# Mixer B's value products over two column halves

## The chip, the cores and the metric

The kernel runs on 8 cores of one Trainium2 chip. Each core computes 256 of the 2048 output rows: four cores share one sequence of 1024 rows, and they exchange nothing. The metric is the device time of the slowest core in microseconds, the median of several runs.

## The reference

One encoder layer over two sequences of 1024 rows with 1024 features, all in f32. It normalises its input, projects it, runs two attention mixers on the projections, puts both through one output projection, and ends with a gated feed-forward block that has a width-3 convolution in it. Mixer B is the one that matters here: 8 heads, dense attention over all 1024 keys, values of width 64.

```python
def dense_attention(q, k, v):
    ...
    def one_block(qblk):
        sc = jnp.einsum('bqhd,bkhd->bhqk', qblk, k, preferred_element_type=jnp.float32) * scale
        p = jax.nn.softmax(sc, axis=-1)
        return jnp.einsum('bhqk,bkhd->bqhd', p.astype(v.dtype), v, preferred_element_type=jnp.float32)
```

## The kernel before

The kernel is written engine by engine: each engine has its own stream of instructions, and semaphores tie the streams together. TensorE's stream goes through the input projection (to about 170 us of the span), mixer A's attention (to about 226), the preparation of mixer B's queries, keys and values (to about 275), mixer B's attention (to about 332), the output projection (to about 360) and the feed-forward block.

A core has 256 rows of its own and one of each neighbour, so `NQ` is 258 query columns. Keys come in `NT` = 8 chunks of 128. Attention works on transposed scores: for a head and a chunk, `scores` multiplies 128 keys by 258 queries, and ScalarE takes the exponential into `prob[h % 2][:, c]`, 128 keys by 258 queries in f32. The row maximum of each query was found beforehand by `max_scores` and enters the scores through an extra row of the queries.

`pv` (L749 to L767) then sums over the keys: the stationary side of each product is `mx.values(h, c)`, 128 keys by 128 columns, of which 64 are the head's values and 64 are ones. The output, in `pv_bank(n)`, therefore holds the weighted values in one half of the partitions and the softmax denominator, repeated 64 times, in the other half. For an even head the values lie in the lower half, for an odd one in the upper; `v_b` stores, for two heads, values, ones, ones, values, so that `values` is one slice. ScalarE's `evict` copies the half with the values to `oh` and the half with the denominator to `dh`, and later `spread_den` moves the denominators to the other half by a product with a permutation.

These operands are plain f32. The score products and all large weight products use f32r operands, split into a high and a low part, and three products for each.

The order is written out in `attention`: while head h's scores are computed, the value products of head h - 1 run in three parts, chunks 0 to 2, 3 to 5 and 6 to 7 (`PV_CUTS = (3, 6)`), with score products and row maxima of other heads between them. Chunks 3 to 5 and 6 to 7 come together where no row maximum is left to put between. The last head's eight chunks follow right behind the attention, and behind them the first products of the output projection (`mix_slice`, L887), which wait for the normalised output of mixer A.

Of the kernel before, what the change touches and what calls it, by code (L numbers as in the profile page):

```python
# [35 lines left out]
NQ = OWN + 2  # L36
NT = S // P
NK = D // P
HEADS = 8
HA = 64  # L40
# [81 lines left out]
def encoder_kernel(nc: bass.Bass, xt, xr, xres, w_in, w_uq, w_uk, w_uv, w_o, w_up, w_down, small, g_lora, g_final,  # L122
                   conv_wb, ident, sel, cos_a, sin_a, cos_b, sin_b, logc_t, logc_q, out):
    with ExitStack() as ctx:
        BASE = 16512

        def place(name, shape, dt, kb):
            return nc.alloc_sbuf_tensor_at(name, shape, dt, offset=BASE + int(round(kb * 1024)))
# [59 lines left out]
        prob = [place(f"prob{i}", [P, NT, NQ], F32, R_P + 8.0625 * i) for i in range(2)]  # L188
# [72 lines left out]
        def bank(i):  # L261
            return pair[i // 2][:, HALF * (i % 2):HALF * (i % 2) + HALF]
# [127 lines left out]
        def pv_bank(n):  # L390
            return bank(LAST_PV_BANK) if n == NH - 1 else o_bank
# [269 lines left out]
        def _(pe):  # L661
# [41 lines left out]
            for i, (u, t) in enumerate(JOBS):  # L703
                n, b = UNITS[u][2], W_BUF[u]
# [4 lines left out]
                for part, (_, ks) in enumerate(w_parts(u)):  # L709
# [4 lines left out]
                    for k in range(NK)[ks]:  # L714
                        for m, (lhs, rhs) in enumerate(passes3(at_hi[:, k, tok], at_lo[:, k, tok], w_hi[b][:, k], w_lo[b][:, k])):
                            mm = pe.matmul(dst, lhs, rhs, start=(k == 0 and m == 0), stop=(k == NK - 1 and m == 2))  # L716
# [38 lines left out]
            def pv(mx, h, first, end):  # L755

                n = mx.n0 + h
                pe.wait_ge(s_p, n * CP + (end + 1) // 2)
                if first == 0 and n == NH - 1:

                    pe.wait_ge(s_mx, NH * NQT)
                elif first == 0 and n > 0:
                    pe.wait_ge(s_oev, n)
                for c in range(first, end):
                    mm = pe.matmul(pv_bank(n)[:, 0:NQ], mx.values(h, c), prob[h % 2][:, c], start=(c == 0), stop=(c == NT - 1))  # L765
                if end == NT:
                    mm.then_inc(s_pv, 1)  # L767

# [5 lines left out]
            def attention(mx):  # L774
                for h in range(HEADS):
                    def maximum(place):
                        if place < len(mx.maxima.get(h, ())):
                            max_scores(mx, *mx.maxima[h][place])

                    scores(mx, h, 0)  # L780
                    scores(mx, h, 1)

                    late = fin(h - 1) is not None
                    if h + 1 < HEADS and not late:
                        query_lo(mx, h + 1)
                    maximum(0)
                    if h:
                        pv(mx, h - 1, 0, PV_CUTS[0])
                    if h + 1 < HEADS and late:
                        query_lo(mx, h + 1)  # L790
                    if fin(h) is not None:
                        spread_den(mx, fin(h), mx.n0 + min(h + 2, HEADS))
                    scores(mx, h, 2)
                    maximum(1)
                    if mx is MixerB and h == 0:
                        pe.wait_ge(s_osq, 1)
                        pe.wait_ge(s_ql, mx.n0 + 2)
                        o_square_sums(0)
                    scores(mx, h, 3)
                    if h:  # L800
                        pv(mx, h - 1, *PV_CUTS)
                    maximum(2)
                    if h:
                        pv(mx, h - 1, PV_CUTS[1], NT)
# [35 lines left out]
            for i, (kind, a, half) in enumerate(PREP):  # L840
# [23 lines left out]
                if i in EARLY_B:  # L864
                    h, qt = EARLY_B[i]
# [808 lines left out]
```

## Time and profile before

| | us |
|---|---|
| median of 3 runs | 564.91 (563.95 to 565.12) |
| profiled execution, its own time | 565.68 |
| its span, slowest core | 563.9 |
| spans of the 8 cores | 560.1 to 563.9 |
| TensorE busy in the span | 524.4 |
| VectorE, ScalarE, GpSimd busy | 355.2, 288.7, 240.1 |

The profile names TensorE's matmuls PE and its weight loads PEld, VectorE DVE, ScalarE ACT and GpSimd POOL. A record's length is a latency: matmuls are pipelined, so the next one of a series starts before the one ahead has ended. What a record costs is read from the distance between starts. Where a row gathers several records (x6), its length goes from the first start to the last end. The rows further down come from these views: the busy shares; a table of stretches, whose columns are the stretch, its length, then for PE, PEld, DVE, ACT and POOL the busy time and number of records, then the granted clock of TensorE, the DMA share and GB/s; groups of one line and shape, with busy time, mean ns of one, and idle time ahead; the chain of waits that ended last, as start, length and what; and the timeline, as start, length, engine, line, operation and tiles.

### The profile page before, as it was taken

The page shows a single profiled execution, that of the slowest core. Times are in us where ns is not written, and L with a number is a line of the kernel's source. Part 1 is how long each engine was busy: PE and PEld are TensorE (multiplying, and loading weights), DVE is VectorE, ACT ScalarE, POOL GpSimd, SP SyncE. Part 2 cuts the span into 40 slices and gives each one's busy share as a digit, 9 for nine tenths or more (in the row PEclk, how much of TensorE's full clock was granted, in tenths as well). Part 3 has the DMA queues.
Part 4 walks back from the last instruction along what each step waited for, and adds up shares of the span by engine and source line. Part 5 has one row for each costly group of instructions (what it writes and reads, how often), then busy time and mean ns, then how long its engine had stood idle before and what let it go on. Part 6 is the DMA issues. An engine that isn't in the chain of part 4 may idle for free.

```text
span 563.9 us, 8831 instructions; the slowest of 8 cores (560.1 to 563.9 us)
## 1 busy us (share of the span) xinstructions
PE 524.4 (93%) x3506; PEld 488.4 (87%) x3506; DVE 355.2 (63%) x492; ACT 288.7 (51%) x519; POOL 240.1 (43%) x165
## 2 busy tenths in 40 slices
PE   1799999999999999869999989989999999999993
PEld 1799999999988888747899979979999999999992
DVE  3474562553347875848445348887787787787774
ACT  4588443371125545736345565575456456446454
POOL 1583442442011523400001241766766776776662
PEclk9899999999998999969999999999999999999997
DMA  8991404230101000620400278043545545445412
GB/s 225 322 268 56 150 0 149 77 90 7 72 23 74 1 1 0 102 52 0 150 1 1 75 220 267 1 163 136 187 155 221 178 158 224 165 173 223 150 38 75
DMA packets 14992, 65.26 MB, mean 116 GB/s; under 512 B 1757, under 2 KB 2525, under 8 KB 11239
## 3 DMA queue, kind: packets, MB, share of 16 engines
q1 hardware_dynamic: 14951, 64.69, 34.8%
q8 instruction: 28, 0.46, 0.3%
q14 instruction: 13, 0.11, 0.1%
HBM read 61.51 MB, written 1.05 MB: 111 GB/s over the span
## 4 chain that ended last, share of the span: by engine, by line
PE 86%; DVE 6%; ACT 2%; DMA 2%; issue 2%; SPq 1%; POOL 0%; ACTq 0%; DVEq 0%
PE pair L716 23%; PE pair L918 21%; PE pair L665 11%; PE pair L988 10%; PE pair L765 10%; PE pair L686 4%; PE pair L887 4%; DMA xtok<-in_xr 2%; PE pair L676 2%; DVE on L1539 1%; DVE qf L1467 1%; PE pair L700 1%; PE pair L739 1%; DVE y L1560 0%; SPq L408 0%
## 5 line engine op out<-in xcount | busy, mean ns | idle before, releaser
L716 PE MATMUL pair<-w_hi,at_hi 128*128 128x256 f32 (+1 forms) x328 | 100.5, 306 | 15.2 <-DVE w_lo L1311 11.7
L716 PE MATMUL pair<-w_hi,at_lo 128*128 128x256 f32 (+1 forms) x328 | 98.3, 300 | 0.0
L716 PE MATMUL pair<-w_lo,at_hi 128*128 128x256 f32 (+1 forms) x328 | 98.3, 300 | 0.0
L918 PE MATMUL pair<-xn_hi,wu_hi 128*128 128x258 f32 x336 | 95.4, 284 | 2.2 <-DVE wu_lo L1487 1.5
L918 PE MATMUL pair<-xn_hi,wu_lo 128*128 128x258 f32 x336 | 95.3, 284 | 0.0
L918 PE MATMUL pair<-xn_lo,wu_hi 128*128 128x258 f32 x336 | 94.9, 282 | 0.0
L621 POOL TENSOR_TENSOR wu_lo<-wu_st,wu_hi 128x1024 fp32r<-128x1024 f32 x22 | 74.3, 3375 | 48.1 <-ACT wu_hi L1229 48.1
L716 PEld LDWEIGHTS pair<-w_hi,at_hi 128*128 128x128 f32 x328 | 63.5, 193 | 16.2 <-issue 11.7
L1491 DVE TENSOR_TENSOR wd_lo<-wd_st,wd_hi 128x1024 fp32r<-128x1024 f32 x22 | 68.4, 3111 | 2.2 <-ACT wd_hi L1233 1.7
L918 PEld LDWEIGHTS pair<-xn_hi,wu_hi 128*128 128x128 f32 x336 | 63.5, 189 | 3.9 <-DVE wu_lo L1487 1.7
L918 PEld LDWEIGHTS pair<-xn_lo,wu_hi 128*128 128x128 f32 x336 | 63.6, 189 | 0.7
L716 PEld LDWEIGHTS pair<-w_lo,at_hi 128*128 128x128 f32 x328 | 63.4, 193 | 0.7
L716 PEld LDWEIGHTS pair<-w_hi,at_lo 128*128 128x128 f32 x328 | 63.4, 193 | 0.2
L918 PEld LDWEIGHTS pair<-xn_hi,wu_lo 128*128 128x128 f32 x336 | 63.4, 189 | 0.0
L1130 ACT ACTIVATE prob<-pair 128x516 f32<-128x516 f32 x64 | 37.7, 600 | 41.4 <-DVE pair L1407 22.4
L1290 ACT CAST hh<-hf 128x256 fp32r<-128x256 f32 x22 | 8.9, 407 | 79.7 <-POOL hf L651 79.7
L1379 DVE TENSOR_REDUCE qlo_b<-pair 128x1 f32<-128x1024 f32 (+1 forms) x24 | 29.2, 1218 | 30.5 <-PE pair L686 30.5
L1377 DVE CUSTOM_DVE_ANT_0 pair<-pair,log_q 128x1024 f32<-128x1024 f32 (+1 forms) x24 | 29.4, 1227 | 26.1 <-PE pair L686 26.1
L577 POOL TENSOR_TENSOR o_t<-oh,rden 128x258 f32<-128x258 f32 x8 | 6.0, 749 | 91.6 <-DVE rden L1417 91.5
L1229 ACT CAST wu_hi<-wu_st 128x2048 fp32r<-128x2048 f32 x22 | 41.8, 1903 | 0.0
L1550 DVE SCALAR_TENSOR_TENSOR conv<-pair,convt,conv 128x256 f32<-128x256 f32 x44 | 21.1, 480 | 31.5 <-ACT conv L1278 31.5
L651 POOL TENSOR_TENSOR hf<-conv,conv 128x256 f32<-128x256 f32 x22 | 35.9, 1630 | 3.4 <-ACT conv L1283 3.4
(220 smaller groups left out, 1286.1 us busy)
## 6 DMA issues: line engine op xcount, KB each, us to landing
wu_st<-in_w_up SPq DMA_DIRECT2D x22, 1024.0 KB, 5.7
wd_st<-in_w_down SPq DMA_DIRECT2D x22, 512.0 KB, 3.6
w_st<-in_w_in SPq DMA_DIRECT2D x12, 512.0 KB, 5.5
xst<-in_xt SPq DMA_DIRECT2D x8, 512.0 KB, 10.5
xtok<-in_xr SPq DMA_DIRECT2D x8, 512.0 KB, 7.0
wo_st<-in_w_o SPq DMA_DIRECT2D x4, 1024.0 KB, 8.0
w_st<-in_w_in SPq DMA_DIRECT2D x4, 416.0 KB, 8.2
kb_hi<-krt_hi SPq DMA_DIRECT2D x1, 1056.0 KB
```

Source lines behind the costliest of these rows:

```text
L621: pool.tensor_tensor(wu_lo[j % 3][:, 1], wu_st[j % 3][:, 1], wu_hi[j % 3][:, 1].bitcast(F32), ALU.subtract).then_inc(s_ulv, 1)
L651: pool.tensor_tensor(hf[e][:], conv[e][0][:], conv[e][1][:], ALU.mult).then_inc(s_h, 1)
L665: mm = pe.matmul(dst, lhs, rhs, start=(m == 0), stop=(m == n - 1))
L716: mm = pe.matmul(dst, lhs, rhs, start=(k == 0 and m == 0), stop=(k == NK - 1 and m == 2))
L765: mm = pe.matmul(pv_bank(n)[:, 0:NQ], mx.values(h, c), prob[h % 2][:, c], start=(c == 0), stop=(c == NT - 1))
L918: mm = pe.matmul(dst, lhs, rhs, start=(k == 0 and m == 0), stop=(k == NK - 1 and m == 2))
L988: mm = pe.matmul(pair[3 - tt][:, c], lhs, rhs, start=(j == 0 and m == 0), stop=(j == NF - 1 and m == 2))
L1130: act.activation(prob[h % 2][:, c], st_pair(i), ACT.Exp).then_inc(s_p, 1)
L1229: act.copy(wu_hi[j % 3][:], wu_st[j % 3][:]).then_inc(s_uh, 1)
L1377: dve.tensor_tensor_reduce(sc, sc, log_q2[:] if t == NQT - 1 else log_q[:, t], 1.0, -3e38, ALU.add, ALU.max, to).then_inc(s_mx, 1)
L1379: dve.tensor_reduce(to, sc, AXX, ALU.max).then_inc(s_mx, 1)
L1491: dve.tensor_tensor(wd_lo[j % 3][:], wd_st[j % 3][:], wd_hi[j % 3][:].bitcast(F32), ALU.subtract).then_inc(s_dl, 1)
```

## The change

In `pv`, mixer A's products stay as they are. For mixer B each product of a key chunk is issued as two: one over columns 0 to 63 of the stationary side into partitions 0 to 63 of the PSUM bank, and one over columns 64 to 127 into partitions 64 to 127. Both read the same 258 columns of probabilities. Each half has its own accumulation from chunk 0 to chunk 7, and the semaphore is raised by the last product, that of the upper half.

```diff
                 for c in range(first, end):
-                    mm = pe.matmul(pv_bank(n)[:, 0:NQ], mx.values(h, c), prob[h % 2][:, c], start=(c == 0), stop=(c == NT - 1))
+                    if mx is MixerA:
+                        mm = pe.matmul(pv_bank(n)[:, 0:NQ], mx.values(h, c), prob[h % 2][:, c], start=(c == 0), stop=(c == NT - 1))
+                        continue
+
+                    for side in range(2):
+                        cols = slice(side * HA, (side + 1) * HA)
+                        mm = pe.matmul(pv_bank(n)[cols, 0:NQ], mx.values(h, c)[:, cols], prob[h % 2][:, c], start=(c == 0), stop=(c == NT - 1))
                 if end == NT:
                     mm.then_inc(s_pv, 1)
```

Six lines are added, so lines behind L765 have numbers higher by 6 in the changed kernel. The order of everything else stays. TensorE's stream in mixer B's attention, around the last two of a head's three parts, reads in the kernel before (`prob` and `v_b` are the operands of the value products, `khl`, `kb` and `qb` those of scores and maxima):

```order
L665 MATMUL pair<-qlo_116,kb_hi 128x258
L765 MATMUL pair<-prob_106,v_b 128x258 x3
L686 MATMUL pair<-kb_hi,qb_hi 128x512 x2
L765 MATMUL pair<-prob_106,v_b 128x258 x2
L665 MATMUL pair<-qb_hi,kb_hi 128x258
```

and in the changed kernel:

```order
L665 MATMUL pair<-qlo_116,kb_hi 128x258
L771 MATMUL pair<-prob_106,v_b 64x258 x6
L686 MATMUL pair<-kb_hi,qb_hi 128x512 x2
L771 MATMUL pair<-prob_106,v_b 64x258 x4
L665 MATMUL pair<-qb_hi,kb_hi 128x258
```

Three products of 128 output partitions have become six of 64, and two have become four, at the same places between the same neighbours.

## Rows read from the trace of the kernel before

**Rows 1.** The page, busy us and share of each engine.

```profile
PE 524.4 (93%) x3506; PEld 488.4 (87%) x3506; DVE 355.2 (63%) x492; ACT 288.7 (51%) x519; POOL 240.1 (43%) x165
```

**Rows 2.** Table of stretches, most of mixer B's attention.

```profile
275.00:290.00 15.00, 15.00 (x91) 13.57 (x90) 7.17 (x6) 5.66 (x12) 0.00 (x0) 1.00 0.01 1
290.00:305.00 15.00, 15.00 (x94) 13.66 (x93) 8.17 (x9) 7.66 (x15) 0.74 (x1) 1.00 0.00 0
305.00:320.00 15.00, 15.00 (x94) 13.74 (x93) 6.78 (x7) 8.37 (x16) 5.31 (x2) 1.00 0.05 11
```

**Rows 3.** Groups by line and shape: value products; 2-row transposes.

```profile
L765 PE MATMUL pair<-prob,v_b 128*128 128x258 f32 x128 | 31.0, 380 | 0.0
...
L676 PE MATMUL pair<-idn,ktok 2*128 2x2 f32 x8 | 0.8, 202 | 0.0
```

**Rows 4.** Timeline, score products, then a stretch of value products; matmuls, then loads.

```profile
303.44 0.28 PE L665 MATMUL pair<-qb_hi,kb_lo 96*128 96x258 f32 x1
303.55 0.28 PE L665 MATMUL pair<-qlo,kb_hi 97*128 97x258 f32 x1
303.68 1.47 PE L765 MATMUL pair<-prob,v_b 128*128 128x258 f32 x6
...
303.44 0.19 PEld L665 LDWEIGHTS pair<-qlo,kb_hi 97*128 97x128 f32 x1
303.56 1.18 PEld L765 LDWEIGHTS pair<-prob,v_b 128*128 128x128 f32 x6
```

**Rows 5.** Chain of waits, mixer B's attention and behind it.

```profile
275.83 1.31 PE pair L765 x6
...
326.40 2.19 PE pair L765 x10
329.39 1.28 ACT L1209
...
331.30 1.78 DVE rinv L1482
...
334.79 3.46 PE pair L887 x18
```

**Rows 6.** Timeline, the last value products and the first product behind them.

```profile
326.24 5.83 PE L765 MATMUL pair<-prob,v_b 128*128 128x258 f32 x26
...
334.79 0.36 PE L887 MATMUL pair<-on_hi,wo_hi 128*128 128x258 f32 x1 [2.72 <-DVE on_lo L1423]
```

**Rows 7.** Timeline, transposes with a stationary side of 65 and 97 columns.

```profile
180.76 0.49 PE L700 MATMUL pair<-idn,qlo_a 128*65 128x128 f32 x3
...
301.43 0.49 PE L700 MATMUL pair<-idn,qlo_b 128*97 128x128 f32 x3
```

**Rows 8.** Timeline, a product and the four full-size transposes behind it; then their loads.

```profile
56.86 0.35 PE L716 MATMUL pair<-w_hi,at_lo 128*128 128x416 f32 x1
57.05 0.60 PE L676 MATMUL pair<-idn,ktok 128*128 128x128 f32 x4
...
56.87 0.55 PEld L676 LDWEIGHTS pair<-idn,ktok 128*128 128x128 f32 x4
```

**Rows 9.** Timeline, 2-row transposes between full-size products; matmuls, then loads.

```profile
108.63 0.28 PE L716 MATMUL pair<-w_hi,at_lo 128*128 128x256 f32 x1
108.84 0.41 PE L676 MATMUL pair<-idn,ktok 2*128 2x2 f32 x4
...
108.84 0.32 PEld L676 LDWEIGHTS pair<-idn,ktok 2*128 2x128 f32 x4
109.18 0.19 PEld L716 LDWEIGHTS pair<-w_hi,at_hi 128*128 128x128 f32 x1
109.28 0.19 PEld L716 LDWEIGHTS pair<-w_lo,at_hi 128*128 128x128 f32 x1
```

**Rows 10.** Table of stretches, the output projection's first products.

```profile
335.70:339.00 3.30, 3.30 (x16) 3.12 (x15) 0.13 (x1) 2.38 (x3) 0.00 (x0) 0.50 1.00 315
```

## The prediction

> **What bounds the kernel now.** First the page's busy shares: TensorE is busy for 93% of the span, VectorE for 63%, ScalarE for 51% [rows 1]. So the first question about any edit on TensorE is whether the stretch that it touches is one of the 7% in which that engine waits. The table by stretch answers it for mixer B's attention, which runs from about 275 to 332 us: in three stretches of 15 us TensorE is busy for 15.00 of 15.00, at a granted clock of 1.00 of 2.4 GHz, while VectorE has 6.8 to 8.2 us of work and ScalarE 5.7 to 8.4 [rows 2]. Next the groups by line: the value products of mixer B are 128 matmul records of 380 ns, with no idle time ahead of any of them [rows 3]. The program issues 64 such products (8 heads by 8 key chunks), so an f32 product is two records, each with a weight load of its own. The 380 ns are a latency, not a cost; the cost is the distance between two starts. The timeline gives it: six records fill 1.47 us, so the distance is (1.47 - 0.38) / 5 = 0.218 us, while the f32r products beside them, with as many moving columns, start 0.12 us apart (303.44, then 303.55) [rows 4]. Last the chain of waits. Between 275 and 329 us it holds 19 stretches of this line, 112 records in all (12 stretches of 6, 5 of 4 and 2 of 10, from the "x6" at 275.83 to the "x10" at 326.40), and nothing but TensorE work between them [rows 5]. The missing 16 records are the last head's: the chain leaves TensorE at 328.6 with head 6's last product, goes through ScalarE and VectorE (rms, rinv, on), and comes back at 334.79. The last head's products lie beside that detour, and TensorE then stands idle from 332.07 to 334.79, 2.72 us [rows 6].
>
> So a microsecond added to the first 112 records is a microsecond on the kernel. The last 16 have 2.7 us of cover.
>
> **What the change does to TensorE.** Nothing leaves, nothing changes place, no wait is added, no DMA or queue of another engine is touched. Each of the 64 products becomes two, over 64 columns each, with the same 258 moving columns of probabilities. At two records to an f32 product that is 256 records in place of 128, in the order left, left, right, right for each chunk. Four terms follow.
>
> *Streaming.* Does a narrower product stream faster? The trace says no: three transposes with a stationary side 65 wide take 0.49 us and three 97 wide take 0.49 [rows 7]; four of 128 take 0.60, one step of 0.11 more [rows 8]. Width is free; the moving columns set the distance. So a half product costs 0.218 us like a whole one, and the time depends on whether a left record and a right one may stream at once. No two records of the kernel before could, since they share all columns. Left and right here share neither array columns nor output partitions nor weights, only the moving operand, which is read for each anyway. The bounds are full overlap (0 for this term) and none (128 x 0.218 = 27.9 us). I take overlap, on the ground that nothing in the program ties the halves to each other; none is the second rival. The Trainium skill, "TensorEngine Tiling (Array Packing)", section Key Properties, says that tiles are independent and may load weights and multiply in parallel; no row of this kernel shows two at once.
>
> *Tail.* With overlap the order left, left, right, right lets the second left run beside the first right, and the second right beside the next chunk's first left. In the steady state a chunk still takes two steps of 0.218. But the first left and the last right stand alone, so a stretch of n chunks takes 2n + 1 steps, not 2n. 19 stretches x 0.218 = 4.1 us. (The last stretch counts through head 6's products, whose end releases ScalarE.)
>
> *Change of array shape.* The kernel before has one place with a narrower array: transposes with 2 rows, in which a 32-row part is addressed. Usually the weight load of a record starts when the matmul ahead of it starts: transposes of full size load at 56.87 after a matmul start at 56.86 [rows 8]. The 2-row ones load at 108.84 after a start at 108.63, 0.21 later and 0.07 before that matmul's end (108.63 + 0.28) [rows 9]. On the way back the load of the full array starts at 109.18, again 0.07 before the end of the last small one (108.84 + 0.41 = 109.25), and the next load, which marks the start of its matmul, comes 0.10 later, at 109.28 [rows 9]. So the engine drains when the shape changes. Column halves are a change of shape too; I take the same price. Going in: load at 0.21, the load of 64 columns 0.05 (half of 0.10, an estimate), less the usual 0.12: 0.14 us. Coming out, behind an f32 record of 0.38: 0.38 - 0.07 + 0.10 - 0.218 = 0.19 us. 19 entries make 2.7 us; 18 exits make 3.4, as the last falls into the idle 2.7. Bounds: nothing, if column halves need no drain, and 7.0 if the 64-column load takes the full 0.10. The Trainium skill, "TensorEngine Tiling (Array Packing)", Key Properties, says that a change of tiling mode, as opposed to a change of tile, drains the engine; the rows agree on the first, and for the second no run here shows a case.
>
> *Loads inside a stretch.* Every load of the trace starts with the matmul ahead of it, never earlier: at 303.44 for the f32r products, and the six f32 loads follow the same rule [rows 4]. If that holds for halves, the first right can start only a load (0.05) after the second left, and the next left a load after the second right. That is 2n - 1 waits of 0.05 in a stretch of n chunks. For the 56 chunks on the chain: 112 - 19 = 93 waits, 4.7 us. Bounds: 0, if a load for the free half goes ahead, and 9.3 us at 0.10 a load. I keep 4.7, since it is what the rows show.
>
> **Sum.** 4.1 + 2.7 + 3.4 + 4.7 = 14.9 us. The profiled execution took 565.68 us (span 563.9); the median of the three runs is 564.91, so its terms carry over within 0.2%. 564.9 + 14.9 = **579.8 us**.
>
> **Rivals.**
> Loads go ahead. If the load of a free half does not wait for the matmul in front of it, the 4.7 us go and the time is 575.1 us. For: the halves hold separate weights. Against: no load in the trace does it [rows 4]; but none there had a free half to go to. The Trainium skill's page "TensorE: Matmul & The Clock Gate", section Measured speedup vs the span model, gives some 4 ns from one tile's start to the next, which is this rival; an estimate by that page would put 93 x 0.004 = 0.4 us in place of 4.7, and no run here shows it.
>
> No overlap. Left and right stream one after the other. 112 x 0.218 = 24.4 us on the chain. The last head's 16 more take 3.5 us and an exit of 0.41; its last record, which started at 332.07 - 0.38 = 331.7, would start at 335.2 and the next line at 335.6, 0.8 us past 334.79 [rows 6]. With the shape changes: 24.4 + 0.8 + 2.7 + 3.4 = 31.3. One thing comes back: after the 2.72 us of idle the engine runs from 335.70 to 339.00 at a granted clock of 0.50, which is 1.2 GHz: 16 records in 3.30 us, where 14 at 0.12 and two f32 ones at 0.218 would take 2.1 [rows 10]. Without the idle stretch those 1.2 us may go: 564.9 + 30.1 = 595.0 us. For: every pair of records in this trace is one behind the other, and both halves read the same operand. Against: nothing they write or hold is shared.
>
> Not slower. This needs the half products to be cheap, one by one: with 6.1 us of shape changes, 256 records must start less than (27.9 - 6.1) / 256 = 0.085 us apart. At 0.07, the distance of the 2-row transposes ((0.41 - 0.20) / 3) [rows 3, 9], it would be 17.9 + 6.1 - 27.9 = -3.9 us, 561 us. Against it stand the rows in which width is free [rows 7, 8].
>
> The change does not do what it says: if the two halves were run as one instruction again, 564.9 us. The built program holds 128 separate products, so hardly.
>
> **How the numbers follow.** Overlap with loads in order 0.36, overlap with loads ahead 0.25, no overlap 0.31, something dearer still (a drain between left and right, over 600 us) 0.04, as before 0.02, faster 0.02. The first is the likeliest, so 579.8. The range reaches down to overlap with cheap shape changes (564.9 + 4.1 + 3 = 572) and up over no overlap with its dearer entries (595.0 + 3 = 598). Left out are about 0.08 below and 0.08 above. A measurement of this kernel can tell about 0.2% from no change: faster by more 0.02, within it 0.02, slower 0.96.
>
> **What would show it.** In the profile of the changed kernel the value line has 256 records with 64 columns. A 3-chunk stretch, 1.47 us from first start to last end now, would last 6 x 0.218 + 5 x 0.05 + 0.38 = 1.94 us under my forecast, with starts in pairs 0.05 apart; 1.69 us with loads ahead and the starts of a pair almost together; 11 x 0.218 + 0.38 = 2.78 us with no overlap and even distances. Shape changes show as a first load 0.07 us before the end of the matmul ahead, where now it starts with it. The share of the chain on the value line grows by the sum, and every other stretch keeps its length. If records of 64 columns are closer than 0.11 us to the next of the same half, the streaming term is wrong; if first loads start with the matmul ahead, the shape term is.

## The result and the profile after

| | before | after |
|---|---|---|
| median, us | 565.12 | 573.28 |
| profiled execution, its own time | 565.68 | 573.61 |
| its span, slowest core | 563.9 | 571.8 |
| spans of the 8 cores | 560.1 to 563.9 | 565.2 to 571.8 |

The ratio is 1.0136, with a 95% interval from 1.0114 to 1.0159: slower by some 7.7 us. (In some executions of either kernel the cores of a die run longer at a lower clock. Those are left out of every ratio here, so a median can lie a little off it.)

The page of the changed kernel: busy us by engine, then the share of the chain by line.

```profile
PE 532.1 (93%) x3634; PEld 481.9 (84%) x3634; DVE 355.5 (62%) x492; ACT 289.2 (51%) x519; POOL 240.3 (42%) x165
...
PE pair L716 23%; PE pair L924 21%; PE pair L665 11%; PE pair L994 10%; PE pair L766 5%; PE pair L771 5%; PE pair L686 4%; PE pair L893 4%; DMA xtok<-in_xr 2%; PE pair L676 2%; DVE on L1545 1%; PE pair L700 1%; DVE qf L1473 1%; PE pair L739 1%; DVE at_lo L1322 0%
```

TensorE has 128 records more than in [rows 1] and is busy for 7.7 us more. Its weight loads are 128 more too, and busy for 6.5 us less (481.9 against 488.4). The other engines are within 0.5 us of what they were. The groups by line and shape, as in [rows 3]:

```profile
L771 PE MATMUL pair<-prob,v_b 128*64 128x258 f32 x256 | 32.1, 388 | 0.0
...
L771 PEld LDWEIGHTS pair<-prob,v_b 128*64 128x64 f32 x256 | 16.6, 136 | 11.6 <-issue 2.2 <-ACT prob L1136 1.5
```

256 records of 64 columns, as the program says, and each about as long as a whole one was (388 ns, where [rows 3] has 380). Yet twice as many of them are busy for 32.1 us where 128 were for 31.0. So they lie on top of one another. The table of stretches, as in [rows 2]:

```profile
276.00:291.00 15.00, 15.00 (x110) 10.63 (x111) 6.11 (x5) 6.02 (x13) 0.00 (x0) 1.00 0.00 1
291.00:306.00 15.00, 15.00 (x107) 10.06 (x105) 7.58 (x8) 6.28 (x12) 0.74 (x1) 1.00 0.00 1
306.00:321.00 15.00, 15.00 (x108) 10.34 (x106) 6.84 (x8) 5.73 (x12) 4.56 (x1) 1.00 0.00 0
```

TensorE is still the bound, never idle in these rows, at the full clock. The chain of waits, as in [rows 5]:

```profile
277.60 1.46 PE pair L771 x12
...
309.02 1.46 PE pair L771 x12
310.48 0.67 PE pair L686 x2
311.15 1.02 PE pair L771 x8
...
317.41 0.47 PE pair L686 x2
...
334.32 2.35 PE pair L771 x20
...
339.37 1.78 DVE rinv L1488
...
342.87 3.83 PE pair L893 x18
```

The same 19 stretches stand on it (12 of x12, 5 of x8, 2 of x20). From the first one's start to the last one's end it is 334.32 + 2.35 - 277.60 = 59.07 us, where before it was 326.40 + 2.19 - 275.83 = 52.76 [rows 5]: 6.3 us more. A three-chunk stretch takes 1.46 where it took 1.31, and the two L686 products behind it take 0.67, where the same two behind a score product take 0.47. So each stretch pays 0.15 us at its start and 0.20 at its end, and nothing in between.

What a stretch looks like inside stands in the timeline, for matmuls and then loads, at the place of [rows 4]:

```profile
308.63 0.28 PE L665 MATMUL pair<-qb_hi,kb_lo 96*128 96x258 f32 x1
308.74 0.28 PE L665 MATMUL pair<-qlo,kb_hi 97*128 97x258 f32 x1
308.95 1.53 PE L771 MATMUL pair<-prob,v_b 128*64 128x258 f32 x12
310.41 0.74 PE L686 MATMUL pair<-kb_hi,qb_hi 96*128 96x512 f32 x2
...
308.63 0.19 PEld L665 LDWEIGHTS pair<-qlo,kb_hi 97*128 97x128 f32 x1
308.95 1.07 PEld L771 LDWEIGHTS pair<-prob,v_b 128*64 128x64 f32 x12
310.41 0.30 PEld L686 LDWEIGHTS pair<-kb_hi,qb_hi 96*128 96x128 f32 x2 [0.39 <-issue]
```

Twelve records take 1.53 us, where six took 1.47. The first load starts at 308.95, 0.07 before the end of the product ahead (308.74 + 0.28 = 309.02); before it started with that product's start. On the way out the load of L686 starts at 310.41, 0.07 before the end of the last value product (308.95 + 1.53 = 310.48).

To see the records one by one, the window on the same timeline is closed at 308.958, at 308.965, at 309.226 and at 309.235; xN counts the records that have started by then:

```profile
308.95 0.43 PE L771 MATMUL pair<-prob,v_b 128*64 128x258 f32 x1
308.95 0.44 PE L771 MATMUL pair<-prob,v_b 128*64 128x258 f32 x2
308.95 0.65 PE L771 MATMUL pair<-prob,v_b 128*64 128x258 f32 x3
308.95 0.66 PE L771 MATMUL pair<-prob,v_b 128*64 128x258 f32 x4
```

The records start in pairs. By the trace's nanoseconds the twelve starts are at 308.955 and .962, 309.223 and .230, 309.441 and .447, and so on to 310.097 and 310.104: 7 ns inside a pair, 0.217 us from pair to pair. Two records of one half cannot be 7 ns apart (the third experiment has them 0.217 apart), so a pair is a left and a right one (the trace does not name the half of a record; it is told from these distances). But the program's order is left, left, right, right, each f32 product being two records. The first right record starts ahead of the second left one.

The last product's cover is as it was: TensorE idles 2.73 us (2.72 in [rows 6]) before the output projection, and then runs below full clock for a while, 0.66 here where [rows 10] had 0.50:

```profile
342.87 0.55 PE L893 MATMUL pair<-on_hi,wo_hi 128*128 128x258 f32 x1 [2.73 <-DVE on_lo L1429]
...
343.80:347.10 3.30, 3.30 (x20) 3.24 (x19) 0.11 (x1) 2.36 (x3) 0.00 (x0) 0.66 1.00 325
```

**Stages of all eight cores.** One length is used from here on: the attention stage, from the start of the first score product that reads `kb_lo` (at 266.5 us in the profile before, some 9 us ahead of the first value product) to the start of the last product that reads `v_b`, taken from the trace of each core. Beside it stands the time from there to the start of the first `on_hi` product; it holds the 0.38 us of the last value record, so an idle time of 2.72 us stands there as 3.10. Medians of the 8 cores; the stage differs by at most 0.15 us among the cores of one kernel.

| kernel | stage, us | from there to `on_hi`, us |
|---|---|---|
| before | 65.12 | 3.10 |
| changed | 71.44 | 3.11 |
| e1, all left, then all right | 78.81 | 2.54 |
| e2, halves on other chunks | 71.47 | 3.12 |
| e3, one half twice | 99.14 | 0.31 |
| e8, first chunk of a part only | 73.08 | 2.40 |
| e4, mixer A too | 71.45 | 3.11 |
| e5, one stretch for a head, whole | 70.09 | 3.10 |
| e6, one stretch for a head, halves | 72.07 | 3.11 |
| e7, two chunks at once | 58.08 | 4.86 |
| e11, the changed kernel again | 71.45 | 3.11 |

The change adds 6.32 us to this stage on every core. The slowest cores differ by 7.9 us of span. Of the other 1.6, 1.8 lie ahead of the stage, where the cores of the changed kernel differ among themselves by 6.2 us, and behind it 0.2 are won back. Where they might come from is taken up at e11.

### The profile page after: what moved, and what is told of

It is laid out like the page before. It is cut to its first block, busy times and chain, and to the rows that moved or that the text cites. A ratio compares the mean times of both kernels' runs of the same rounds, so it can differ in the third digit from the quotient of the medians.

```text
span 571.8 us, 9087 instructions; the slowest of 8 cores (565.2 to 571.8 us)
## 1 busy us (share of the span) xinstructions
PE 532.1 (93%) x3634; PEld 481.9 (84%) x3634; DVE 355.5 (62%) x492; ACT 289.2 (51%) x519; POOL 240.3 (42%) x165
## 4 chain that ended last, share of the span: by engine, by line
PE 87%; DVE 6%; ACT 2%; DMA 2%; issue 2%; SPq 1%; POOL 0%; ACTq 0%; DVEq 0%
PE pair L716 23%; PE pair L924 21%; PE pair L665 11%; PE pair L994 10%; PE pair L766 5%; PE pair L771 5%; PE pair L686 4%; PE pair L893 4%; DMA xtok<-in_xr 2%; PE pair L676 2%; DVE on L1545 1%; PE pair L700 1%; DVE qf L1473 1%; PE pair L739 1%; DVE at_lo L1322 0%
```

## The experiments

The theory after the result: halves overlap wholly whatever the order, and the whole price is the change of shape, 0.14 us into a stretch and 0.20 out of it. Rivals: overlap depends on the order of issue or on a shared moving operand; the price goes with the number of records. The edits of e1 to e4 and e8 are shown against the changed kernel. The one of e5 and e6 is made to the kernel before and to the changed one, that of e7 is shown against e6, and that of e9 against the kernel before. All are cut to the lines that matter.

**e1. All left products of a part, then all right ones.**

```diff
-for c in range(first, end):
-    for side in range(2):
+for side in range(2):
+    for c in range(first, end):
```

> Within each stretch all products of the left half are issued first, then all of the right half. In the trace of the changed kernel the records start in pairs 7 ns apart, although the program issues left, left, right, right. Theory A: each half takes its own next record, whatever stands between them in the program; then nothing changes: the time from the first score product of mixer B to the last value product stays at 71.4 us (65.1 before the change) and a stretch of 3 chunks at 1.15 us from its first to its last start. Rival: TensorE starts matmuls in the order of the program and only looks past one record; then the left records of a stretch stream alone before the right ones, up to 12 steps of 0.217 in place of 6 for 3 chunks, and the stage grows to some 95 us, the time to about 595.

578.48 us, beside 565.18 for the kernel before; stage 78.81, between the two. The timeline of a part of three chunks, what follows it, and a part of two chunks:

```profile
317.96 2.01 PE L771 MATMUL pair<-prob,v_b 128*64 128x258 f32 x12
319.90 0.70 PE L739 MATMUL pair<-dh,selt 128*128 128x258 f32 x2
...
325.05 1.10 PE L771 MATMUL pair<-prob,v_b 128*64 128x258 f32 x8
```

The part of two chunks takes what it takes in the changed kernel; the part of three takes 2.01 in place of 1.53. Its starts, in us behind the first, sorted into two rows of 0.217 steps:

```
left   0     0.268 0.486 0.708 0.924 1.141
right              0.492 0.761 0.978 1.200 1.417 1.633
```

The right row begins with the third left record, when three left ones that stand ahead of it in the program have not started. In the two-chunk part four left records stand ahead; there the first right one starts 13 ns behind the first left, again past three. So a record goes ahead of up to three unstarted ones of the other half, no more: the second record of the product under way and one whole product. The first of the last head's two parts, with eight left records ahead, bears it out: there the right row begins 5 ns behind the fifth left record. "Whatever the order" falls in that form; for the order left, left, right, right, which needs a reach of one, it holds. A three-chunk part costs 1.633 - 1.149 = 0.48 us more than in the changed kernel; the 14 of heads 0 to 6 make 6.8 of the 7.4 us by which the stage is longer.

**e2. The right half takes the part's chunks in reverse**, so that the two halves mostly do not read the same probabilities.

```diff
+k = end - 1 - i if side else c
-mm = pe.matmul(pv_bank(n)[cols, 0:NQ], mx.values(h, c)[:, cols], prob[h % 2][:, c], ...)
+mm = pe.matmul(pv_bank(n)[cols, 0:NQ], mx.values(h, k)[:, cols], prob[h % 2][:, k], ...)
```

> The right half takes the chunks of each stretch in the opposite order, so that left and right mostly read different columns of probabilities at the same moment; the sums are the same. Theory A: the halves overlap whatever they read; the stage stays at 71.4 us and the time at about 571. Rival: they overlap only because both read the same moving columns at the same time; then all but the middle chunks of a stretch run one after the other, and the stage grows by up to 4 steps of 0.217 for each stretch of 3 chunks, some 15 to 20 us in all (587 or more).

571.67 us; stage 71.47, as in the changed kernel (71.44). The overlap does not need a common moving operand.

**e3. Both products into the same half.**

```diff
-mm = pe.matmul(pv_bank(n)[cols, 0:NQ], ...
+mm = pe.matmul(pv_bank(n)[0:HA, 0:NQ], ...
```

> Both products of a chunk go into the same lower half (the values and the ones are added up there, the upper half is left as it was, so the attention of mixer B is not computed). As many records of 64 columns as in the changed kernel, but no second half to overlap with. Theory A: the records start evenly 0.217 us apart; the stage to the last value product is 65.1 + 128 x 0.217 + 6.3 = 99.2 us; the wait of 3.1 us behind it falls below 0.5; the time is 565.1 + 27.8 + 6.3 - 2.7 - 1.2 = 595. Rival: a 64-column record alone is cheaper than a full one, 0.11 us; then the stage is about 71 us as in the changed kernel, and the pairs there show nothing of overlap.

596.32 us; stage 99.14. Timeline, a part of three chunks and one of two:

```profile
319.73 2.83 PE L771 MATMUL pair<-prob,v_b 128*64 128x258 f32 x12
...
323.15 1.95 PE L771 MATMUL pair<-prob,v_b 128*64 128x258 f32 x8
```

This kernel leaves mixer B's attention uncomputed. Twelve records in one half take 2.83 us against 1.53 in two, with starts 0.217 apart. This is the price of no overlap, and it shows that the overlap comes from the two halves: a narrow product alone is no cheaper than a wide one.

**e8. Halves for the first chunk of a part only; the other chunks whole.**

```diff
-if mx is MixerA:
+if mx is MixerA or c != first:
```

> Only the first chunk of each call is issued as two halves, the others as one product over all 128 columns. The array changes its shape as often as in the changed kernel (21 times in and 21 times out ahead of the last head), but there are 42 more records ahead of the last head in place of 112. Theory B (the cost is the drain at each change of shape, 0.14 going in and 0.20 coming out): the stage is 65.1 + 21 x 0.34 = 72.3 us or a little more, the time about 571 to 573. Rival (the cost goes with the number of additional records and loads): 6.3 x 42 / 112 = 2.4 us, a stage of 67.5 us, 567.5.

572.53 us; stage 73.08, above the changed kernel's 71.44 though 82 records fewer are issued. Timeline, a part of three chunks and what follows it (L766 issues the whole products here):

```profile
318.03 0.66 PE L771 MATMUL pair<-prob,v_b 128*64 128x258 f32 x4
318.62 1.14 PE L766 MATMUL pair<-prob,v_b 128*128 128x258 f32 x4
319.41 0.82 PE L686 MATMUL pair<-kb_hi,qb_hi 96*128 96x512 f32 x2
```

There are now 23 ways in and 23 out in the stage. At 0.34 for a way in and out (0.142 + 0.195, worked out below) that is 65.12 + 7.8 = 72.9. The price goes with the changes of shape, not with the records; the rival's 67.5 is far off.

**e4. Mixer A's products in halves too.**

```diff
-if mx is MixerA:
-    mm = pe.matmul(pv_bank(n)[:, 0:NQ], mx.values(h, c), ...)
-    continue
```

> Mixer A's value products are issued as two halves as well. They stand in 19 stretches like those of mixer B. Theory B (0.14 us for each change into the half shape, 0.20 for each change back, nothing else): mixer A's stage grows by 19 x 0.34 = 6.4 us, mixer B's stays at 71.4, the time is 565.1 + 6.3 + 6.4 = 577.8 us. Rival (the cost of mixer B is special to it, or hidden in mixer A behind VectorE's masks): mixer A's stage grows by less than 2 us, 571 to 573 us.

Ratio 1.0217 (1.0191 to 1.0243), 576.7 and 577.6 us. The price comes a second time, at another place of the program: mixer B's stage is 71.45, and the one from mixer A's first value product to mixer B's first score goes from a median of 93.12 to 98.37, 5.3 us where 6.4 were expected. Where the missing 1.1 us went was not looked into.

**e5 and e6. A head's eight chunks in one stretch**, whole in e5 and in halves in e6, so that the chain holds 7 ways into such stretches and not 19.

```diff
-if h:
+if h and mx is MixerA:
...
-pv(mx, h - 1, *PV_CUTS)
+pv(mx, h - 1, *(PV_CUTS if mx is MixerA else (0, NT)))
```

> The kernel before, with a head's eight chunks of mixer B in one stretch in place of three; products over 128 columns. It is the base for the next run. The same work in another order: the stage to the last value product stays at 65.1 us if TensorE waits for nothing new, and is longer by what the scores then wait for ScalarE; 565 to 570 us.

> The changed kernel with a head's eight chunks in one stretch: as many half products as in the changed kernel, but 7 stretches in place of 19. Theory B: against the run with whole products in one stretch the stage to the last value product is longer by 7 x 0.14 + 6 x 0.20 = 2.2 us, a third of 6.3. Rival (the cost goes with the number of records): 6.3 us again.

Ratio 1.0117 (1.0092 to 1.0143) for e5 and 1.0120 (1.0095 to 1.0145) for e6. The order itself costs 5.0 us (stage 70.09 against 65.12), but between the two the halves now add 1.98, not 6.32. The whole times, 0.2 us apart with intervals of some 2.9 us, can't tell the two kernels apart; the reading rests on the stage. The chain of waits of e5, first and last stretch on it:

```profile
277.53 3.49 PE pair L765 x16
...
328.98 3.50 PE pair L765 x16
```

and of e6:

```profile
279.94 3.64 PE pair L771 x32
...
333.27 3.66 PE pair L771 x32
```

A stretch of 32 half records is 0.15 us longer than one of 16 whole ones: one way in, whatever the length. Seven ways in and six out make 7 x 0.142 + 6 x 0.195 = 2.2 (the two prices are worked out below).

**e7. Halves that share the work:** values without ones (`own` is the 64 columns with the head's values), one product for each chunk, even chunks in the left half, odd ones in the right, order as in e6.

```diff
-cols = slice(side * HA, (side + 1) * HA)
-mm = pe.matmul(pv_bank(n)[cols, 0:NQ], mx.values(h, c)[:, cols], ...)
+cols = slice(c % 2 * HA, (c % 2 + 1) * HA)
+mm = pe.matmul(pv_bank(n)[cols, 0:NQ], mx.values(h, c)[:, own], ...)
```

> One stretch for a head, and each chunk is multiplied once, with its 64 values only: even chunks in the lower half, odd ones in the upper. The ones, so the denominators, and the sum of the two halves are left out. Theory A': the halves overlap with unlike moving columns as well, so a head takes 8 steps of 0.217 in place of 16: the stage is that of whole products in one stretch, less 64 x 0.217 = 13.9, plus 2.2 for the changes of shape, some 53 us, unless ScalarE's exponentials then set the pace (4 x 0.6 a head, so hardly); the time some 553 us. Rival: the halves gain nothing with unlike work; the stage is that of the run with halves in one stretch, about 67 us.

Ratio 0.9911 (0.9884 to 0.9937), 559.3 and 560.5 us. The stage is 58.08, 13.99 below e6; the expectation had the same step, but from a base of 65, where the order of e5 and e6 starts from 70 and more. Chain of waits, the first stretch:

```profile
277.50 1.89 PE pair L771 x16
```

1.89 in place of 3.64: half the time for half the records, though the two halves now hold different keys and read different probabilities. This is what column halves are good for, but the softmax denominators and the sum of the two halves are missing.

**e11. The changed kernel once more**, for the remainder of 1.6 us.

> The changed kernel once more, to tell how much of its 8.2 us stands apart from the 6.3 us by which mixer B's stage is longer on every core. Theory B alone: the same 6.3 us in the stage, and a time 6.3 us above the kernel before, 571.4, with a ratio of 1.011. If there is a second cost outside of the stage, the ratio stays at 1.0136 or above and the stage behind the idle stretch (the output projection, 24.9 to 27.1 us by core) is longer than before on most cores again.

Ratio 1.0142 (1.0121 to 1.0162); stage 71.45. The lower end is 6.8 us, so something above the stage's 6.3 is there. Averaged over all executions of the two kernels, the mean of the eight cores goes from 560.6 to 567.7 us (7.1 more) and the slowest core from 562.8 to 570.5 (7.7 more). The later stages do not show the 0.8 reliably: the first products of the output projection take 24.9 to 26.4 us in the kernel before and 24.9 to 27.1 in the changed one, by how long the half clock lasts behind the idle time, with medians of 25.4 before, 26.2 in the changed kernel and 25.6 in e11. Ahead of the stage, where the program was not changed, the medians of the cores are 264.8 before, 265.2 in the changed kernel and 265.7 in e11. The other profiles lean the same way, with 265.0 to 266.2 in e1, e2, e3, e6 and e8, which have more value records, and 264.0 to 264.5 in e5, e7 and e12, which have no more than before; but e9, with no more, has 265.8 (cores 4 to 7), and cores of one kernel lie up to 8 us apart there. No run tests it, so it stays open.

**e9 and e12. Complete kernels on the lines of e7**, with the denominators from sums of the probabilities over the chunks on VectorE: in e9 chunk pair by chunk pair, in e12 with one reduction for each head. A product with ones then spreads the sums over the partitions, and GpSimd adds the two halves.

```diff
+dve.tensor_tensor(psum2[:], first, src[:, 2 * step + 2:2 * step + 4], ALU.add).then_inc(s_sum, 1)
...
+mm = pe.matmul(t_bank[cols, 0:NQ], ones[:, cols], pd[side][:], start=True, stop=True)
```

> A whole kernel on what the earlier runs showed: in mixer B each chunk is multiplied once by its 64 values, even chunks in the lower half, odd ones in the upper; ScalarE copies both halves to the head's partitions and GpSimd adds them; the denominators come from chunk sums that VectorE makes (3 adds of 516 columns and one of 258 a head, some 2.2 us, 18 us in all, beside 26 us of work in a stage of 65), multiplied by ones once a head, in two halves for two heads. Value products in two stretches a head, 4 chunks each. Theory A' with B: the stage is 65.1 - 64 x 0.217 + 14 x 0.14 + 13 x 0.20 = 55.8 us if TensorE waits for nothing new, one more change of shape in the output projection, a time of 565.1 - 9 = 556; with the 5 us that the order of the one-stretch runs cost, 561. Rival: VectorE's sums hold up the row maxima and the exponentials (prob is overwritten two heads later), TensorE waits for them, and the stage is no shorter than 65 us.

Ratio 1.0107 (1.0083 to 1.0132), 568.9 to 571.3 us. On core 5 the stage is 62.53 us, 2.6 shorter than before, but the wait behind it is longer by 5.9. TensorE's waits on that core, in mixer B's attention and behind it (us in total, times, longest):

```profile
PE pair L915 <- DVE on_lo L1453: 8.6, 1, 8.6
PE pair L695 <- DVE qlo_b L1409: 3.2, 2, 3.0
```

and the timeline of VectorE, GpSimd and TensorE there:

```profile
303.56 4.92 DVE L1468 TENSOR_TENSOR psum<-prob 128x516 f32<-128x516 f32 x1
308.40 1.21 DVE L1409 TENSOR_REDUCE qlo_b<-pair 128x1 f32<-128x1024 f32 x1
...
310.14 0.62 DVE L1468 TENSOR_TENSOR psum<-psum,prob 128x516 f32<-128x516 f32 x1
...
303.22 4.71 POOL L620 TENSOR_TENSOR wo_lo<-wo_st,wo_hi 128x2048 fp32r<-128x2048 f32 x1 [6.16 <-ACT wo_hi L1232]
...
309.67 1.22 PE L695 MATMUL pair<-kb_hi,qb_hi 96*128 96x512 f32 x2 [3.01 <-DVE qlo_b L1409]
312.11 1.13 PE L789 MATMUL pair<-prob,v_b 128*64 128x258 f32 x4
```

A sum that otherwise takes 0.62 to 1.12 us takes 4.92 while GpSimd splits a weight tile (4.71 us). The row maximum behind it comes late, TensorE waits 3.0 us, and behind that its four value records take 1.13 us where e8's took 0.66, at a granted clock of 0.50. GpSimd's other split (322.85 to 327.39) meets the sum of 3.30 us; on all eight cores both sums end 0.55 to 0.56 us behind the split. In the kernel before, the row maxima beside the same split take 1.23 us, as elsewhere. The wait ahead of the output projection is 8.6 us, where e7 idled for 4.5: on the chain of waits the last sums, one of 3.30 us among them, stand ahead of `rinv`:

```profile
324.65 3.30 DVE psum L1468
...
331.89 1.03 DVE psum L1468
...
333.70 1.76 DVE rinv L1530
```

> The whole kernel of the run before, with what held it up there taken away: VectorE's adds for the chunk sums took up to 4.9 us each while GpSimd split a weight, held up a row maximum, and TensorE waited 3.8 us in mixer B's attention (after which the granted clock was down) and 8.6 us behind it. Now one reduction of VectorE makes a head's chunk sum (2064 elements, some 2.3 us, read from one operand) at the start of the next head, the last head's sum comes behind the first normalised outputs, and ScalarE computes mixer A's rms ahead of the last copies. Theory A' with B: the stage to the last value product is 55 to 57 us (65.1 in the kernel before), the wait behind it 3 to 4 us, the time 564 - 9 = 555 to 558 us, faster than both kernels. Rival: the denominators cost VectorE as much in this form, TensorE waits for row maxima again, and the time is 562 us or more.

Ratio 1.0171 (1.0140 to 1.0202), 571.9 to 577.0 us: the rival's side. The stage is 69.59 us, not the 55 to 57 expected. The groups by line and shape, then TensorE's waits:

```profile
L1467 DVE TENSOR_REDUCE pd<-prob 128x258 f32<-128x2064 f32 x8 | 31.2, 3913 | 1.9 <-ACT prob L1159 1.9
```

```profile
PE pair L694 <- DVE qlo_b L1411: 9.1, 6, 2.5
PE pair L914 <- DVE on_lo L1455: 3.1, 1, 3.1
```

The reduction over eight chunks takes 3.91 us, not the 2.3 that was estimated, and TensorE waits six times for the row maxima behind it, 9.1 us together. No complete version came out ahead of the kernel before. Other ways to the denominators (two heads' values in one product, which needs more buffers of probabilities, or sums on another engine) were not tried.

## Why the prediction was right, and where it was not

Predicted were 579.8 us, 572 to 598; measured 573.28. The direction, the bound and the kind of cost were right, the sum of 14.9 us was nearly twice the 7.7 to 8.2 measured. Two of its four terms failed. That the time still fell into the range, 1.3 us above its lower end, is partly luck: with those two terms at 0 the sum is 571.0, below the range, whose lower end keeps the tail, and a remainder that no term foresaw brought it in. Overlap without a tail was not among the rivals.

**What bounds the kernel: right.** All of the stage's 6.3 us lies on the 19 stretches of the chain [rows 5], and the last head's part stays under the idle time before the output projection [rows 6].

**Streaming: right.** A half record costs as much as a whole one (e3), and left and right run at once (71.44 against e3's 99.14). The ground given, that nothing ties the halves to each other, was borne out: even the common operand does not matter (e2, e7).

**Tail: wrong, 0 in place of 4.1 us.** The step that failed is "the first left and the last right stand alone, so a stretch of n chunks takes 2n + 1 steps". It took the order of issue for the order of starts. The starts show pairs from the first record on; the first right record passes the second left one. How far that reaches, three records, shows in e1.

The Trainium skill, "TensorE: Matmul & The Clock Gate", Part 3, section The mechanism, calls matmuls "strict FIFO, no reordering". The starts of the changed kernel and of e1 differ from that for products in different column halves; the measurement decides.

**Loads inside a stretch: wrong, 0 in place of 4.7 us.** The step that failed is that a load for a free half waits for the matmul ahead, "what the rows show". No row of the kernel before had a free half to load, as the rival said. Here the first four loads start at 308.953, .960, 309.008 and .015, all before the second pair of matmuls (309.223). The rival "Loads go ahead", at 575.1, came nearest, and still held the tail.

The Trainium skill, the same page, "TensorE: Matmul & The Clock Gate", section Measured speedup vs the span model, has some 4 ns from tile to tile; the trace of the changed kernel has 7 inside a pair.

**Change of array shape: right, 6.1 against 6.3 us.** Read from the 2-row transposes [rows 9], the price was 0.14 going in and 0.19 coming out. By the nanoseconds of the trace, going in, the first load starts 0.210 behind the start of the product ahead; the second pair then comes 0.269 behind the first, where later ones come 0.217 apart, 0.052 more; with the usual 0.12 taken off, that is 0.142. Coming out, the second score product starts 0.533 behind the last value record, where before it was 0.336; over all 18 places, with other products behind some of them, it is 0.195 in the mean. Together 19 x 0.142 + 18 x 0.195 = 6.2. e8 and e6 show that the number of changes sets it.

The Trainium skill, "TensorEngine Tiling (Array Packing)", section Key Properties, says that a change of tiling mode drains the engine and a change of tile does not. These runs agree on both: 0.34 us for a stretch, nothing from left to right inside it (pairs 0.217 apart, like whole records).

With the two failed terms at 0 the forecast would have been 564.9 + 6.1 = 571.0. Most of the 2.3 us missing to the measured time is the remainder that e11 left open.

## What to carry to other kernels

Products over two column halves of the array run at the same time, so twice the instructions cost nothing by themselves; what costs is each place where such a stretch meets full-width products, 0.34 us for the way in and out beside f32r neighbours. So count the stretches, not the products, and join stretches before splitting them, if the order allows it without waits of its own; here joining them saved 4.3 us and cost 5.0 (e5, e6). The split gains only where the two halves do different work that was serial before (e7), and then the work that rode along for nothing in the other half, here the denominators, has to find a place on another engine, where others may wait for it (e9, e12).

## What was not expected of the hardware

- A record starts ahead of up to three unstarted records of the other column half (pairs 7 to 13 ns apart; in e1 the right row begins 0.49 us late when six stand ahead).
- A VectorE sum of 128x516 took 4.92 us beside GpSimd's 4.71 us weight split, otherwise 0.62 to 1.12 (e9).
- A VectorE reduction of 128x2064 that reads with a stride took 3.91 us (e12), where the row maximum over 128x1024 took 1.21 (e9).
